# A first tile run alone up to its projection, and query projections over four PSUM banks, in a two-layer streaming encoder on eight cores

## Chip, cores and metric

The kernel runs on the 8 cores of one Trainium2 chip as one program. A core's number chooses its role. The metric is the device time in microseconds of the slowest core, as the median of the runs.

## The reference

Two layers of an encoder trunk run over 1024 new prompt tokens (eight tiles of 128) and 64 tokens of a running stream. What matters here is the start of a layer:

```python
u = rms_norm(h, norm_g) @ w_in                 # 1024 -> 3912 columns
(a_q, a_k, a_v, a_gate, i_q, i_k, i_w, r_q, r_k, r_v, r_gate) = split_cols(u)
q = rms_norm(a_q.reshape(B, T, N_HEADS, HEAD_DIM), q_norm_g)
k = rms_norm(a_k.reshape(B, T, N_KV_HEADS, HEAD_DIM), k_norm_g)
rel = relu(einsum('bqhd,bsd->bqhs', i_q, k_idx_all) * IDX_SCALE)
score = einsum('bqhs,bqh->bqs', rel, i_w * IDX_HEAD_SCALE)   # the 256 best keys are kept
```

Then attention over the 256 chosen keys, a retention branch with a state, two gated outputs and `w_out`, and a gated per-layer embedding follow.

## The kernel before

**Roles.** Each core takes whole tiles and computes what it needs of the layer by itself; no core waits for another. Core 0 does tiles 0 to 7 in the first layer and tile 7 in the second. Cores 1, 4, 5 and 6 have fewer tiles, core 2 the sample, cores 3 and 7 nothing.

**Numbers.** Each weight and each hidden value is split into two float16 halves. A product is three matmuls (high by high, high by low, low by high) for each of 8 blocks of 128 rows, so a `projection` (L381) is 24 matmuls of 512 columns, or of 328 for chunk 0, which holds keys, values, index keys and head weights (`kvi`). A weight's piece is one 128-row block of a chunk. SyncE loads it (`load_piece`, L348) into one of five staging buffers; ScalarE writes its high half (L353, counted by `whi`), VectorE (L360) or the pool (L367, L369) its low half, counted by `wlo` or `wlo_pool`. SyncE reuses a staging buffer when the piece five before has its low half.

**First stage of layer 0** (L443 to L762), one loop over the tiles `i` on each engine:

- SyncE: `hidden_in` loads x tile `i` (L501); then pieces, tables, and the keys' outputs.
- ScalarE: `square` (L538) sums a tile's squares; `hidden_high` (L394) writes the high half of the transposed tile; L567 copies the `kvi` projection of the tile before (`freed` of bank 0 or 1).
- Pool: `root` (L596, L598), the reciprocal root of the sum, and the keys' own roots (L619, L621).
- VectorE: `normed` (L644) scales a tile; `hidden_low` (L400); then the keys' squares, norms (L669 to L702, the last counted by `twice`) and one low half of a later chunk.
- TensorE: `hidden` (L718) transposes a tile in eight pieces over two of banks 2, 3, 4; `projection`; and `keys` (L733, L734) transposes the keys of the tile two before. At the end it projects the first index query (chunk 1), which the second stage takes up.

Each engine runs its own instructions strictly in the order written. A wait is for a semaphore. A stage is a `Block`: behind it all engines meet, and only then does any go on (`PEq L487` in the profile's rows).

**Second stage**: index scores (L2081, L2101), and at its end the attention queries 0 and 1 are projected ahead, into banks 0 and 1.

**Third stage** (L2122 to L2326): `STAGE3` is a list of 16 turns: query projections `aq` 0 to 7, then gate projections `ag` 0 to 7. In turn `q` TensorE projects (waiting for its bank to be freed by VectorE's L2271 or L2278) and then transposes query `q - 2` (L2323), for which it waits for `part_lo`, counted by VectorE's L2262 one turn later than L2271. VectorE also runs the search for the 256th score, two passes of it on ScalarE (L1083), the others itself (L1102, L1156). Behind the 16 turns, `project_ahead` makes two projections for the next stage.

The banks are dealt by a `Ring`: each `next()` gives the next bank in turn, with the number of its use. `rA` holds banks 0 and 1, `rT` banks 2 and 3.

## Time and profile before

| what | value |
|---|---|
| median of 3 runs | 1079.76 us (1077.5 to 1108.81) |
| profiled execution | 1074.94 us |
| its span, core 0 (the slowest) | 1073.1 us, mean granted TensorE clock 0.971 |
| TensorE busy (matmuls) | 932.5 us, 87% |
| VectorE / ScalarE / pool busy | 732.1 / 548.2 / 420.4 us |

PE is TensorE, PEld its weight loads, DVE VectorE, ACT ScalarE, POOL GpSimd and SP SyncE; a q behind a name is that engine's sequencer. Times count from the span's start, in us. A matmul's end is modelled.

### The profile page before, as it was taken

What the parts mean: (1) busy time and instruction counts of PE and PEld (TensorE: products, weight loads), DVE (VectorE), ACT (ScalarE), POOL (GpSimd) and SP (SyncE); (2) the same over time, 40 slices, a digit from 0 to 9 for tenths busy, and PEclk for the clock granted to TensorE, in tenths of its full rate; (3) what the DMA queues carried; (4) which work ended last, traced back from release to release, by engine and by line L of the source; (5) the groups of instructions that cost most, each with busy time, mean ns of one, the idle gap of its engine ahead of it and who ended that gap; (6) DMA issues with size and microseconds to landing.
All of it is one profiled execution on the core that took longest, in us unless ns stands there. A gap on an engine that the chain in (4) does not pass through costs nothing. (4 is left out here: it accounts for less than half of the span.)

```text
span 1073.1 us, 16377 instructions; the slowest of 8 cores (35.6 to 1073.1 us)
## 1 busy us (share of the span) xinstructions
PE 932.5 (87%) x5844; PEld 517.6 (48%) x5844; DVE 732.1 (68%) x1478; ACT 548.2 (51%) x1039; POOL 420.4 (39%) x573
## 2 busy tenths in 40 slices
PE   4869987999999999958888878997999979997985
PEld 3534433444455555535655545543555534443552
DVE  3765877686988878757888786524565757658552
ACT  4735755974134333337656665413343446784651
POOL 1850002631444444325323332102433537888290
PEclk9999998999999999978999999999999999998999
DMA  6522102331000001024323332206443222432120
GB/s 215 161 66 89 60 14 91 131 138 60 10 20 11 21 11 60 1 68 158 98 78 108 119 122 60 90 40 195 153 162 102 71 81 79 129 107 99 45 95 23
DMA packets 52826, 92.28 MB, mean 86 GB/s; under 512 B 8448, under 2 KB 18176, under 8 KB 52736
## 3 DMA queue, kind: packets, MB, share of 16 engines
q1 hardware_dynamic: 52320, 91.06, 25.8%
q8 instruction: 48, 0.79, 0.3%
q14 instruction: 42, 0.34, 0.1%
q10 hardware_dynamic: 416, 0.09, 0.0%
HBM read 74.35 MB, written 16.78 MB: 85 GB/s over the span
## 5 line engine op out<-in xcount | busy, mean ns | idle before, releaser
L381 PE MATMUL PS<-W,H 128*128 128x512 f16 (+1 forms) x2304 | 510.2, 377 | 18.4 <-DVE U L2271 9.3
L381 PEld LDWEIGHTS PS<-W,H 128*128 128x128 f16 x2304 | 224.0, 99 | 260.7 <-DVE U L2271 11.2
L1766 PE MATMUL PS<-W,H 128*128 128x512 f16 x552 | 127.2, 386 | 4.5 <-DVE H L400 2.7
L367 POOL TENSOR_SCALAR U<-U,cols 128x512 f32<-128x512 f32 (+1 forms) x84 | 75.7, 902 | 128.4 <-ACT W L353 127.1
L353 ACT ACTIVATE W<-U,cols 128x512 f16<-128x512 f32 (+1 forms) x168 | 113.9, 707 | 15.7 <-DMA U<-w_chunks 11.0
L369 POOL TENSOR_TENSOR W<-U,W 128x512 f16<-128x512 f32 x88 | 109.8, 1248 | 7.3
L1156 DVE TENSOR_SCALAR_CACHE_REDUCE KIT<-SC,cand,rank 128x384 bf16<-128x384 f32 (+1 forms) x124 | 107.8, 870 | 3.1
L1766 PEld LDWEIGHTS PS<-W,H 128*128 128x128 f16 x552 | 54.2, 99 | 69.7 <-issue 7.0
L360 DVE SCALAR_TENSOR_TENSOR W<-U,cols,W 128x512 f16<-128x512 f32 (+1 forms) x88 | 77.0, 892 | 8.3 <-ACT W L353 7.6
L3095 DVE SCALAR_TENSOR_TENSOR U<-PS,U 128x512 f16<-128x512 f32 (+3 forms) x96 | 52.8, 553 | 40.9 <-ACT U L2974 40.5
L2974 ACT ACTIVATE U<-PS 128x512 f16<-128x512 f32 (+3 forms) x96 | 46.2, 488 | 57.1 <-PE PS L3142 56.8
L1083 ACT ACTIVATE KIT<-SC,st 128x896 bf16<-128x896 f32 (+3 forms) x62 | 67.5, 1089 | 5.8 <-POOL st L1094 3.5
L3142 PE MATMUL PS<-ident,KIT 128*128 128x128 f32 x288 | 49.4, 281 | 16.8 <-DVE U L3095 13.0
L400 DVE SCALAR_TENSOR_TENSOR H<-PS,H 128x512 f16<-128x512 f32 x68 | 45.0, 684 | 13.1 <-ACT H L394 13.0
L2466 POOL TENSOR_TENSOR U<-U,cosT 128x1024 f32<-128x1024 f32 x8 | 18.8, 2355 | 89.3 <-DVE U L2512 89.3
L3158 PE MATMUL PS<-V,U 128*128 128x64 f16 x864 | 41.5, 194 | 12.1 <-DVE U L3048 12.1
L2937 ACT ACTIVATE KIT<-KIT,st 128x128 f32<-128x128 f32 (+7 forms) x64 | 49.3, 770 | 3.1 <-DVE st L3026 2.9
L3142 PEld LDWEIGHTS PS<-ident,KIT 128*128 128x128 f32 x288 | 35.3, 142 | 31.4 <-issue 13.1
L3018 DVE CUSTOM_DVE_ANT_0 KIT<-PS,SC 128x128 f32<-128x128 f32 (+7 forms) x64 | 47.9, 749 | 2.6 <-PE PS L3131 2.5
L3158 PEld LDWEIGHTS PS<-V,U 128*128 128x128 f16 x864 | 37.9, 99 | 21.5 <-DVE U L3048 14.2
L2427 ACT ACTIVATE U<-PS 128x512 f32<-128x512 f32 x8 | 4.8, 598 | 84.0 <-PE PS L381 84.0
L2247 POOL TENSOR_SCALAR st<-st 128x8 f32<-128x8 f32 x8 | 1.6, 199 | 117.6 <-DVE st L2267 117.6
(288 smaller groups left out, 1495.3 us busy)
## 6 DMA issues: line engine op xcount, KB each, us to landing
U<-w_chunks SPq DMA_DIRECT2D x176, 256.0 KB, 3.2
U<-x_prompt SPq DMA_DIRECT2D x16, 512.0 KB, 4.6
p_spill<-U SPq DMA_DIRECT2D x8, 512.0 KB, 4.8
h_spill<-U SPq DMA_DIRECT2D x8, 512.0 KB, 2.7
U<-h_spill SPq DMA_DIRECT2D x8, 512.0 KB, 4.6
KIT<-p_spill SPq DMA_DIRECT2D x8, 512.0 KB, 5.6
U<-w_kvi SPq DMA_DIRECT2D x16, 164.0 KB, 4.2
q_spill<-U SPq DMA_DIRECT2D x8, 256.0 KB, 3.5
```

What stands on the lines that cost most here:

```text
L353: nc.scalar.activation(hi, stage, ACT.Copy, scale=gain).then_inc(S("whi"), 1)
L360: nc.vector.scalar_tensor_tensor(lo, stage, gain, hi, ALU.mult, ALU.subtract).then_inc(S("wlo"), 1)
L367: nc.gpsimd.tensor_scalar(stage, stage, gain, 0.0, ALU.mult, ALU.add).then_inc(S("wscaled"), 1)
L369: nc.gpsimd.tensor_tensor(lo, stage, hi, ALU.subtract).then_inc(S("wlo_pool"), 1)
L381: last = nc.tensor.matmul(b.ap[0:r, 0:w], H16[:, x, k, here], slot[:, y, k, 0:w], start=k == 0 and x + y == 0, stop=k == KT - 1 and x == 1)
L1083: nc.scalar.activation(SIGNS[:, 0:length(t)], source(k), ACT.Sign, bias=bound(k), accum_out=tally(k)).then_inc(S("tally"), 1)
L1156: nc.vector.tensor_scalar(MARKS[:, 0:length(t)], tile_scores(j), cand[:, j:j + 1].bitcast(f32), rank[:, j:j + 1], ALU.is_ge, ALU.add, accu ...
L1766: last = nc.tensor.matmul(b.ap, H16[:, x, k, here], slot[:, y, k, :], start=starts and k == ks[0] and x + y == 0, stop=stops and k == ks[- ...
L2937: nc.scalar.activation(lg, lg, ACT.Exp, bias=NM[:, g % 4:g % 4 + 1], accum_out=DEN[:, 8 * (i % 2) + h:8 * (i % 2) + h + 1]).then_inc(S("pr ...
L3095: nc.vector.scalar_tensor_tensor(lo, src, P_SCALE, hi, ALU.mult, ALU.subtract).then_inc(b.freed, 1)
L3142: last = nc.tensor.transpose(b.ap[0:k, j * P:j * P + P], logits(g)[:, kt * P:kt * P + k], ident[:])
L3158: last = nc.tensor.matmul(o.ap[:, out], PT[m % 3][0:k, 512 * x + j * P:512 * x + j * P + P], V16[0:k, kt, y, at], start=kt == 0 and x + y ...
```

## The change

Four things are different.

1. In the first stage of layer 0, tile 1 waits. SyncE loads tile 0, then five pieces, tile 1, the other three pieces of chunk 0, and only then tile 2 and the tables. `square(1)`, `normed(1)` and `hidden(1)` stand behind the high half, the low half and the projection of tile 0 on their engines. (With one tile, as on core 2, there is no tile 1.)
2. TensorE waits for `wlo` piece by piece inside the first projection.
3. The first index query's projection stands ahead of the last tile's `keys`.
4. In the third stage `rA` holds four banks, 0, 1, 4 and 5, so turn `q` uses bank number `q % 4` of these. `project_ahead(j)` waits for the last of the turns with `n % 4 == j`.

```diff
--- before.py
+++ after.py
@@ -501,19 +501,20 @@
-                        for i in range(1 if layer and n_all > 1 else 0, min(2, n_all)):
-                            hidden_in(i)
-                        first = share(0)[:5]
-                        for n in first:
+                        hidden_in(0)
+                        for n in share(0)[:5]:
+                            load_piece(sp, n)
+                        if n_all > 1:
+                            hidden_in(1)
+                        for n in share(0)[5:]:
                             load_piece(sp, n)
                         for i in range(n_all + LAG + 1):
                             if i + 2 < n_all:
                                 hidden_in(i + 2)
                             if i == 0 and layer == 0:
                                 load_tables(sp)
-                            for n in share(i):
-                                if n not in first:
-                                    load_piece(sp, n)
+                            for n in share(i) if i else ():
+                                load_piece(sp, n)
@@ -539,8 +540,7 @@
-                        for i in range(1 if layer else min(2, n_all)):
-                            square(i)
+                        square(0)
@@ -551,7 +551,7 @@
-                                if layer and i == 0 and n_all > 1:
+                                if i == 0 and n_all > 1:
                                     square(1)
@@ -649,7 +649,7 @@
-                            if i + 1 < n_all and (i or not layer):
+                            if i and i + 1 < n_all:
                                 normed(i + 1)
@@ -657,7 +657,7 @@
-                                if layer and i == 0 and n_all > 1:
+                                if i == 0 and n_all > 1:
                                     normed(1)
@@ -737,21 +737,25 @@
                         hidden(0)
                         for i in range(n_all):
-                            if i + 1 < n_all and (i or not layer):
+                            if i and i + 1 < n_all:
                                 hidden(i + 1)
                             b = use["kvi", i]
                             for j in range(2):
                                 pe.wait_ge(use["T", i, j].freed, use["T", i, j].n + 1)
-                            if i == 0 and layer == 0:
-                                pe.wait_ge(S("wlo"), KT)
                             if b.n:
                                 pe.wait_ge(b.freed, b.n)
-                            projection(layer, b, tiles[i], 0, P).then_inc(b.filled, 1)
-                            if layer and i == 0 and n_all > 1:
+                            if i == 0 and layer == 0:
+                                for k in range(KT):
+                                    pe.wait_ge(S("wlo"), k + 1)
+                                    last = projection(layer, b, tiles[i], 0, P, (k,))
+                            else:
+                                last = projection(layer, b, tiles[i], 0, P)
+                            last.then_inc(b.filled, 1)
+                            if i == 0 and n_all > 1:
                                 hidden(1)
                             if i >= LAG:
                                 keys(i - LAG)
-                        for i in range(max(n_all - LAG, 0), n_all):
+                        for i in range(max(n_all - LAG, 0), n_all - 1):
                             keys(i)
@@ -760,6 +764,7 @@
                         b = first_use(1, 0)
                         projection(layer, b, searched[0], 1, P).then_inc(b.filled, 1)
+                        keys(n_all - 1)
@@ -2140,7 +2145,8 @@
-            rA, rT, _ = rings()
+            _, rT, _ = rings()
+            rA = Ring([bank[j] for j in (0, 1, 4, 5)], [ring_sems[j] for j in (0, 1, 4, 5)])
@@ -2294,7 +2300,7 @@
-                        w = [use[turn] for n, turn in enumerate(STAGE3) if n % 2 == j][-1]
+                        w = [use[turn] for n, turn in enumerate(STAGE3) if n % 4 == j][-1]
```

TensorE's queue at the start of the first stage, before (a row is a line, an operation, its tiles and what it waits for; L718 transposes, L381 projects; `a_hn` counts `normed` tiles, `a_freed` the low halves):

```order
L718 MATMUL PS<-ident,U 128x128 [waits a_hn,s_const]
L718 MATMUL PS<-ident,U 128x128 x7
L718 MATMUL PS<-ident,U 128x128 [waits a_hn]
L718 MATMUL PS<-ident,U 128x128 x3
L718 MATMUL PS<-ident,U 128x128 [waits a_freed2]
L718 MATMUL PS<-ident,U 128x128 x3
L381 MATMUL PS<-W_0,H_0 128x328 [waits a_wlo,a_freed3,a_freed2]
L381 MATMUL PS<-W_0,H_0 128x328 x23
```

The same place now (six more pairs like the second one are left out):

```order
L718 MATMUL PS<-ident,U 128x128 [waits a_hn,s_const]
L718 MATMUL PS<-ident,U 128x128 x7
L381 MATMUL PS<-W_0,H_0 128x328 [waits a_wlo,a_freed3,a_freed2]
L381 MATMUL PS<-W_0,H_0 128x328 x2
L381 MATMUL PS<-W_0,H_0 128x328 [waits a_wlo]
L381 MATMUL PS<-W_0,H_0 128x328 x2
...
L718 MATMUL PS<-ident,U 128x128 [waits a_hn]
L718 MATMUL PS<-ident,U 128x128 x3
L718 MATMUL PS<-ident,U 128x128 [waits a_freed2]
L718 MATMUL PS<-ident,U 128x128 x3
```

The eight transposes of tile 1 moved from ahead of the first projection to behind it, and the projection now has eight waits.

TensorE's queue at the end of the first stage, before (keys of tiles 6 and 7, then the query):

```order
L733 MATMUL PS<-ident,U 128x128 [waits a_freed3,a_twice,a_vki,a_kn]
L733 MATMUL PS<-ident,U 128x128
L734 MATMUL PS<-ident,U 128x128
L733 MATMUL PS<-ident,U 128x128 [waits a_freed4,a_twice,a_vki,a_kn]
L733 MATMUL PS<-ident,U 128x128
L734 MATMUL PS<-ident,U 128x128
L381 MATMUL PS<-W_0,H_0 128x512 [waits a_freed0,a_wlo_pool,a_wlo]
L381 MATMUL PS<-W_0,H_0 128x512 x23
L487 UNCONDITIONAL_BRANCH
```

Now:

```order
L733 MATMUL PS<-ident,U 128x128 [waits a_freed3,a_twice,a_vki,a_kn]
L733 MATMUL PS<-ident,U 128x128
L734 MATMUL PS<-ident,U 128x128
L381 MATMUL PS<-W_0,H_0 128x512 [waits a_freed0,a_wlo_pool,a_wlo]
L381 MATMUL PS<-W_0,H_0 128x512 x23
L733 MATMUL PS<-ident,U 128x128 [waits a_freed4,a_twice,a_vki,a_kn]
L733 MATMUL PS<-ident,U 128x128
L734 MATMUL PS<-ident,U 128x128
L487 UNCONDITIONAL_BRANCH
```

The query's 24 matmuls moved ahead of the last tile's three transposes.

TensorE's queue at the start of the third stage, before (`c_freed0` and `c_freed1` are VectorE's frees of banks 0 and 1):

```order
L381 MATMUL PS<-W_0,H_0 128x512 [waits c_freed0]
L381 MATMUL PS<-W_0,H_0 128x512 x23
L2323 MATMUL PS<-U 128x128 [waits c_both,c_part_lo]
L2323 MATMUL PS<-U 128x128 x7
L381 MATMUL PS<-W_0,H_0 128x512 [waits c_freed1]
L381 MATMUL PS<-W_0,H_0 128x512 x23
L2323 MATMUL PS<-U 128x128 [waits c_part_lo]
L2323 MATMUL PS<-U 128x128 x7
L381 MATMUL PS<-W_0,H_0 128x512 [waits c_freed0]
L381 MATMUL PS<-W_0,H_0 128x512 x23
```

Now (L2329 is what L2323 was):

```order
L381 MATMUL PS<-W_0,H_0 128x512 x24
L2329 MATMUL PS<-U 128x128 [waits c_both,c_part_lo]
L2329 MATMUL PS<-U 128x128 x7
L381 MATMUL PS<-W_0,H_0 128x512 x24
L2329 MATMUL PS<-U 128x128 [waits c_part_lo]
L2329 MATMUL PS<-U 128x128 x7
L381 MATMUL PS<-W_0,H_0 128x512 [waits c_freed0]
L381 MATMUL PS<-W_0,H_0 128x512 x23
```

Nothing moved; two projections lost their wait for a bank, and the later ones wait for the bank's use four turns before. The transposes between them wait as they did.

## Rows read from the trace of the kernel before

**Rows 1.** The cores' spans, and their mean granted clock.

```profile
core 0: 1073.1 us, clock 0.971
core 1: 957.7 us, clock 0.971
```

**Rows 2.** Core 0, third stage: length, busy us (count) by engine, clock, DMA.

```profile
159.10:263.10 104.00, 92.63 (x448) 42.12 (x448) 72.50 (x163) 71.18 (x124) 38.01 (x76) 0.95 0.30 102
```

**Rows 3.** Timeline to 26 us: start, us, engine, line, tiles, [idle before, releaser].

```profile
8.15 0.75 DVE L644 TENSOR_SCALAR U<-U,st 128x1024 f32<-128x1024 f32 x1 [0.27 <-POOL st L598]
...
10.30 2.44 DVE L360 SCALAR_TENSOR_TENSOR W<-U,cols,W 128x328 f16<-128x328 f32 x5
10.88 1.34 SPq L348 DMA_DIRECT2D U<-w_kvi  x3
...
15.50 1.49 ACT L353 ACTIVATE W<-U,cols 128x328 f16<-128x328 f32 x3 [4.66 <-DMA U<-w_kvi]
...
17.52 1.28 DVE L400 SCALAR_TENSOR_TENSOR H<-PS,H 128x512 f16<-128x512 f32 x2
...
19.17 6.04 PE L381 MATMUL PS<-W,H 128*128 128x328 f16 x24
...
25.25 0.45 ACT L567 ACTIVATE U<-PS 128x328 f32<-128x328 f32 x1 [4.20 <-PE PS L381]
```

**Rows 4.** VectorE in one tile (busy, count, clock, DMA); timeline of later tiles.

```profile
35.80:41.69 5.89, 5.22 (x14) 1.00 0.73 220
...
28.12 1.05 ACT L538 ACTIVATE U<-U 128x1024 f32<-128x1024 f32 x1
...
32.13 1.20 ACT L394 ACTIVATE H<-PS 128x512 f16<-128x512 f32 x2 [0.66 <-PE PS L718]
...
56.85 1.16 PE L718 MATMUL PS<-ident,U 128*128 128x128 f32 x8 [2.94 <-DVE H L400]
```

**Rows 5.** Timeline of the first stage's end.

```profile
71.72 0.41 PE L733 MATMUL PS<-ident,U 128*128 128x128 f32 x2 [3.47 <-DVE U L702]
...
73.16 0.47 DVE L683 SCALAR_TENSOR_TENSOR KP<-PS,cols,KP 128x256 f16<-128x256 f32 x1
...
79.40 0.60 ACT L1979 ACTIVATE U<-PS 128x512 f16<-128x512 f32 x1 [6.48 <-PEq L487]
...
80.85 0.62 PE L2081 MATMUL PS<-U 128*128 128x128 f16 x8 [1.75 <-DVE U L2039]
```

**Rows 6.** Third stage: its waits (us in total, times, longest); then its timeline.

```profile
DVE U L2271 <- POOL st L2249: 16.4, 8, 2.1
...
PE PS L381 <- DVE U L2271: 9.3, 7, 4.4
...
172.06 0.45 PEld L2323 LDWEIGHTS PS<-U 128*128 128x128 f16 x8 [2.18 <-DVE U L2262]
...
175.39 8.28 PE L381 MATMUL PS<-W,H 128*128 128x512 f16 x24 [2.71 <-DVE U L2271]
...
180.27 0.76 DVE L2262 SCALAR_TENSOR_TENSOR U<-U 128x256 f16<-128x256 f32 x2
...
217.52 0.75 DVE L2262 SCALAR_TENSOR_TENSOR U<-U 128x256 f16<-128x256 f32 x2
...
220.65 0.61 PE L2323 MATMUL PS<-U 128*128 128x128 f16 x8
```

**Rows 7.** Projections (L381) by stretch: length, busy (count) of PE, PEld; clock, DMA.

```profile
19.10:25.30 6.20, 6.04 (x24) 3.29 (x24) 1.00 0.41 152
...
63.80:67.40 3.60, 3.50 (x24) 2.27 (x24) 1.00 0.06 18
72.00:79.20 7.20, 7.03 (x24) 2.74 (x24) 0.76 0.09 24
81.20:86.70 5.50, 5.34 (x24) 2.31 (x24) 1.00 0.49 171
...
221.00:262.80 41.80, 41.60 (x192) 18.73 (x192) 1.00 0.23 80
```

**Rows 8.** The page's DMA issues, whole program: KB each, median us to landing.

```profile
U<-w_chunks SPq DMA_DIRECT2D x176, 256.0 KB, 3.2
```

## The prediction

> **What bounds the kernel now.** I read the cores' spans first [rows 1]. Core 0 spans 1073.1 us and the next core 957.7; the cores exchange nothing, so only core 0 counts, and the 115 us of slack on the others hide whatever the change does there. The profiled execution took 1074.94 us, 1.84 around the span; that is 4.8 under the median shown (1079.76), so I make the sum against 1074.94 and move the difference over.
>
> The windows by stage come next. The change touches the first stage, which ends where the second's first row stands (79.40) [rows 5], and the third (159.1 to 263.1) [rows 2]. Nothing else is in another order, and each stage ends in a barrier of all engines, so what the two stages gain or lose goes to the end one for one.
>
> The timeline of the first 26 us [rows 3] shows a chain: five pieces of weights are split, VectorE's first low half (one fifth of the 2.44 us row from 10.30) ends at 10.79, SyncE issues the last three pieces at 10.88 as their staging buffers come free, ScalarE idles 4.66 us for them until 15.50, VectorE ends tile 0's low half at 18.80 (17.52 + 1.28), and the projection runs from 19.17 to 25.21, copied out by 25.70.
>
> From there VectorE and the pool set the pace: from one tile's `normed` to the next is 5.89 us, in which VectorE is busy 5.22 [rows 4] and waits for the pool's roots the rest, while TensorE needs 3.50 for a projection [rows 7] and 1.2 for eight transposes [rows 4].
>
> The stage's end [rows 5]: TensorE is through with tile 6's keys at 68.25 (71.72 - 3.47), idles 3.47 us for tile 7's `twice`, then does these keys and only then the query projection, 7.03 us [rows 7] to 79.10. The next stage's first row is at 79.40.
>
> In the third stage TensorE waits for VectorE to free one of two banks: 9.3 us in 7 waits, the longest 4.4 (before 163.34), then 2.71 before 175.39, and 2.2 in the five others [rows 6]. It is the last engine there: its last row ends at 262.70 (221.10 + 41.60) [rows 7], VectorE's at 257.60.
>
> **First stage, the loads and the first projection.** The five first issues move up by one issue of an x tile (0.4). That alone is worth nothing, since ScalarE did not wait for these pieces. What matters is that `square(1)` and `normed(1)` are no longer ahead of the weights; VectorE's low halves began at 10.30, as `normed(1)` ended [rows 3], and can begin now when `normed(0)` is done, at 8.90 (8.15 + 0.75). ScalarE's first high half comes half a microsecond sooner than it did and is not the later of the two. One low half takes 2.44 / 5 = 0.49, so the first ends at 9.4 instead of 10.79. Pieces 5, 6, 7 are then issued at 9.5, 10.0 and 10.4.
>
> In the run before ScalarE had the first of them 4.6 us after issue, with x tile 2 and the tables ahead in the queue. Now they stand ahead of both. Bounds: 4.6 again (ScalarE resumes at 14.1, 1.4 earlier), and less than the program's median of 3.2 for a larger piece [rows 8], since they are smaller. I take 3.2, what congested the queue being behind them: 12.7, so 2.8 earlier, and 2.7 for the last of the three, the issues being now 0.5 apart. The low half of tile 0 ends at 16.1. TensorE starts at once (0.1 instead of 0.37 later, four transposes being gone from its queue): 16.2.
>
> The Trainium skill (DMA: Bandwidth & Descriptors, "Anatomy of one DMA — SWDGE (gpsimd) path") puts one transfer of the pool's own path at about 2.0 us plus bytes over 436 GB/s. As an estimate, that is 2.4 us for a piece and a head 0.8 us better; the row's 4.6 under load speaks against taking it whole.
>
> **Per-piece waits.** VectorE does all eight low halves and then both low halves of tile 0, in one queue, and TensorE waits for the latter before its first matmul. All eight counts are reached by then; the waits save nothing and cost nothing, being met beside matmuls of 0.25 us.
>
> The projection takes 6.04 us against 3.50 for the next [rows 7]: that is the pace of the lower clock for most of its matmuls, although the clock's column shows 1.00, as it does from the span's start. I leave it at 6.1 (6.6 if each of 24 matmuls takes 328 columns at 1.2 GHz), so it ends at 22.3, 2.9 earlier. Call that point E.
>
> **What the head costs.** Tile 1's transposes, halves and square ran under the first projection. Now the transposes follow E. From the like rows of later tiles [rows 4]: 0.7 of transposes until ScalarE's first row, 1.2 for its two rows, 1.05 and the read of the accumulator for `square(3)`, 1.2 in all, and 0.45 for the `kvi` copy. That copy ended 0.5 after E (25.70) and now ends 3.55 after. Everything that VectorE does next (L669, then the pool's roots, then L695, which began 2.05 after the copy) hangs on it. So 3.05 lost, 2.7 to 2.9 gained: +0.2, and with the second projection's later start +0.35. Bounds: -0.6 (landing at 2.4) to +2.1 (landing at 4.6, projection slow throughout). `normed(1)`, `normed(2)` and their squares now fall under the first projection, with x tile 2 issued near 10.9 and needed near 16.5. The tables, issued from 11.4 on, are needed at L695, near 28. These covers hold.
>
> **The query projection inside.** It starts when tile 6's keys are through, 68.3. Its weights are long split. TensorE was at full speed there (3.50 us for tile 7's projection) and does not idle first, so it takes 5.34 as the one at 81.3 [rows 7], to 73.65. Tile 7's `twice` is ready at 71.6, so its keys run at 73.7; from their start to the last VectorE row was 1.91 (71.72 to 73.63) [rows 5], so 75.6, and the barrier 0.3: 75.9 against 79.40. Gain 3.5, of which 1.7 is the clock.
>
> The granted clock fell after that 3.47 us of idling: 0.76 over the projection [rows 7]. The first transposes of stage two now come about 3.1 us after TensorE's last row, where it was 1.75 [rows 5]. A 2.94 us wait before 56.85 did not lower it [rows 4]. If it falls, stage two's first projection costs 1.7 more.
>
> **Four banks.** TensorE's third and fourth queries need no bank freed. The third starts at the stage's first moment, 159.3, at full speed: done 164.6 instead of 170.4. But the queue is in order, and next stand the transposes of query 0, whose halves VectorE writes after the `search_ranks` passes, until 172.0 [rows 6]. TensorE idles 7.4 us. The fourth runs 172.7 to 181.0 if as slow as the row of 8.28; query 1's halves end at 181.03. From then each turn is the transposes (0.61), waiting for `part_lo`, and a projection (5.35) which no bank holds up: 5.96 against VectorE's 6.2 on average (180.27 to 217.52 in six turns). VectorE's pace is its own and the pool's (eight waits, 16.4 us [rows 6]) and doesn't change. So TensorE keeps up with it, and query 7's transposes start at VectorE's 218.27 rather than 220.65, after a projection that waited for L2271. Gain 2.3, less 0.1 to 0.2 of handover: 2.15. After them the same 8 projections, 41.6 us, end at 260.5. VectorE's end, 257.60, had waits for these same projections in it and moves with them, so the stage still ends with TensorE.
>
> **Sum.** +0.35 - 3.5 - 2.15 = -5.3: 1069.6 for an execution like the profiled one, 1074.5 beside the median.
>
> **Rivals.** (a) The head gives what it seems to promise: if the later `kvi` copy is absorbed by waits further down the loop, 2.7 of gain remain: 1074.94 - 2.7 - 3.5 - 2.15, beside the median 1071.4. For it: VectorE waits for the pool in every tile. Against: these waits follow from the copy itself.
>
> (b) The banks give nothing, since another wait takes their place: `part_lo` already follows VectorE. Then 1076.6. Against: the last such row is 2.4 us ahead of the transposes.
>
> (c) Slower: the third stage's new idle time. The clock rows show that 2.71 us of waiting after a slow stretch already cost 2.9 us. After 7.4 us TensorE starts the fourth query at 1.2 GHz: 24 times 512 columns, 10.2 us. If it stays slow for one projection it reaches 182.9, and the following turns recover that. A second slow one puts query 7's transposes at about 224.7, already 3.7 later than before. With a third it is 9.2 later instead of 2.2 earlier, so the whole is 3.15 better in the first stage and 9.2 worse here: 1085.8. It decides from two slow projections on. Against: the slow rows of before turned fast within one projection (7.03, 8.28 rather than 10.2). The Trainium skill (TensorE: Matmul & The Clock Gate, "A second HAM failure mode: psum-queue depth-cycling") tells of bank cycling between whose groups short idles throttle the clock again and again. By that, (c) would be the outcome; the trace has turns with idles of 0.3 to 0.9 us at a granted 1.00.
>
> (d) The clock falls at stage two's start: 1.7 more, 1076.2.
>
> **How the numbers follow.** Forecast 0.60, (a) 0.10, (b) 0.12, (c) 0.06, (d) 0.12. The prediction is 1074.5. The range takes in (a) with the head's better end and the spread of 2.3 us between the two lower runs shown, 1068; and above (b), (d) and the head's worse end, 1074.5 + 2.1 + 1.7 + some of the spread, 1081. (c) stays out. Two per cent is 21.6 us, about what a measurement of this kernel can tell from no change: faster 0.01, within 0.97, slower 0.02.
>
> **What the profile after would show.** The last three `w_kvi` pieces issued near 9.5; ScalarE's row of three near 12.7; the first projection near 16.2 and the next 2.7 us behind its end; the `kvi` copy ending between 25.7 and 26.1; the 512-wide projection at 68 with 5.34 us, the stage's end near 76; in stage three a projection at its first moment, an idle of 7 us after it, the run of 192 matmuls 2 us earlier relative to the stage. I am wrong if VectorE's loop starts before 27 or after 30, if the last keys come later than 76, or if VectorE's turns in stage three change.

## The result, and the profile after

The changed kernel takes 1074.01 us (median of 22 runs), the kernel before 1081.41 (22 runs). The ratio is 0.9918, 95% interval 0.9891 to 0.9946. Both files were timed against each other once more: 0.9959, interval 0.9931 to 0.9986. The change makes the kernel faster, by 0.8% in the first series and by 0.4% in the second, within the two per cent that the prediction called no change; the forecast was 1074.5, a ratio of 0.9951, which only the second interval holds. Runs in which a whole die of the chip was slowed are left out of the ratios.

The cores of the changed kernel, beside [rows 1]:

```profile
core 0: 1072.8 us, clock 0.965
core 1: 952.3 us, clock 0.965
```

The profiled executions differ by 0.3 us only, 1074.94 before and 1074.67 after, although the changed stages are 6 us shorter. So the stages were measured apart, from one stage's first row to the next one's, in every profiled execution of this study. All in us; "copy" is where the first tile's `kvi` copy begins, "rest" all from stage four to the end, which is the same code in every kernel.

| kernel | copy | stage 1 | stage 2 | stage 3 | rest |
|---|---|---|---|---|---|
| before | 25.25 | 79.40 | 79.82 | 103.94 | 809.9 |
| before, again (same_before) | 25.79 | 79.64 | 79.82 | 103.96 | 816.0 |
| changed | 24.18 | 75.87 | 79.82 | 101.49 | 815.6 |
| changed, again (same_after) | 24.98 | 75.12 | 78.82 | 101.64 | 822.8 |
| two_banks | 25.06 | 75.25 | 81.75 | 104.02 | 812.7 |
| old_head | 27.20 | 77.13 | 79.82 | 101.59 | 812.3 |
| old_tail | 24.00 | 78.14 | 79.77 | 102.01 | 812.2 |
| one_wait | 24.06 | 74.19 | 81.11 | 101.69 | 812.0 |
| mid_transposes | 23.35 | 73.77 | 81.37 | 101.56 | 812.5 |
| keys_inside | 24.41 | 73.28 | 79.85 | 101.51 | 817.6 |
| late_one | 25.26 | 77.06 | 79.77 | 97.52 | 814.4 |
| late_two | 24.24 | 74.36 | 81.12 | 94.99 | 823.0 |
| best | 22.46 | 71.40 | 79.82 | 94.80 | 814.8 |

The rest varies by 13 us among executions of the same instructions. The profiled execution of before has the shortest rest of all thirteen; this hides 5.7 of the 6 us. One place of it, TensorE at the end of stage four, first before and then after (columns as in [rows 2]):

```profile
463.00:476.50 13.50, 5.73 (x40) 4.85 (x40) 5.76 (x9) 2.24 (x4) 1.22 (x3) 0.81 0.07 20
```

```profile
457.00:471.50 14.50, 8.27 (x40) 7.31 (x40) 5.01 (x8) 1.72 (x4) 1.21 (x2) 0.64 0.07 19
```

The same 40 matmuls took 5.73 us at a granted 0.81 and 8.27 at 0.64. Over the whole program, too, the two longest rests, 822.8 and 823.0 us, are those of the two lowest mean granted clocks of core 0, 0.951 (same_after) and 0.947 (late_two); the other eleven executions have 0.965 to 0.974. The total of one execution can't judge an edit of a few microseconds; the length of its own stage can.

**The head.** The changed kernel's timeline, to be laid beside [rows 3]:

```profile
8.22 0.75 DVE L644 TENSOR_SCALAR U<-U,st 128x1024 f32<-128x1024 f32 x1 [1.22 <-POOL st L598]
8.89 2.44 DVE L360 SCALAR_TENSOR_TENSOR W<-U,cols,W 128x328 f16<-128x328 f32 x5
...
9.47 1.28 SPq L348 DMA_DIRECT2D U<-w_kvi  x3
...
12.29 1.48 ACT L353 ACTIVATE W<-U,cols 128x328 f16<-128x328 f32 x3 [2.86 <-DMA U<-w_kvi]
...
14.31 1.28 DVE L400 SCALAR_TENSOR_TENSOR H<-PS,H 128x512 f16<-128x512 f32 x2
...
15.70 6.00 PE L381 MATMUL PS<-W,H 128*128 128x328 f16 x24 [4.64 <-DVE H L400]
21.54 1.47 PE L718 MATMUL PS<-ident,U 128*128 128x128 f32 x12
22.17 1.08 ACT L394 ACTIVATE H<-PS 128x512 f16<-128x512 f32 x2 [3.99 <-PE PS L718]
...
24.18 0.44 ACT L567 ACTIVATE U<-PS 128x328 f32<-128x328 f32 x1
...
24.24 3.50 PE L381 MATMUL PS<-W,H 128*128 128x328 f16 x24
...
26.69 0.31 DVE L695 TENSOR_TENSOR U<-U,st 128x128 f32<-128x128 f32 x1 [1.22 <-POOL st L621]
```

The reader is to see three things. The three last pieces are issued 1.4 us earlier and used 2.82 us after that instead of 4.62. The first projection starts 3.47 us earlier. And its copy, now behind the second tile's transposes and halves, comes 2.48 us after the projection's end (21.70) instead of 0.04, so 1.07 us of the gain are left at 24.18.

**The stage's middle and end**, beside [rows 4, 5]:

```profile
55.83 1.94 PE L718 MATMUL PS<-ident,U 128*128 128x128 f32 x8 [2.92 <-DVE H L400]
57.57 5.58 PE L381 MATMUL PS<-W,H 128*128 128x328 f16 x24
...
68.51 5.34 PE L381 MATMUL PS<-W,H 128*128 128x512 f16 x24
...
73.69 0.38 PE L733 MATMUL PS<-ident,U 128*128 128x128 f32 x2
...
75.10 0.48 DVE L683 SCALAR_TENSOR_TENSOR KP<-PS,cols,KP 128x256 f16<-128x256 f32 x1
...
75.87 0.60 ACT L1984 ACTIVATE U<-PS 128x512 f16<-128x512 f32 x1 [1.01 <-PEq L487]
...
77.32 0.62 PE L2086 MATMUL PS<-U 128*128 128x128 f16 x8 [3.14 <-DVE U L2044]
77.78 5.34 PE L381 MATMUL PS<-W,H 128*128 128x512 f16 x24
```

The query projection takes 5.34 us instead of 7.03 and begins 3.56 earlier; the last keys now stand behind it. The first two rows are a loss of this execution, and not of the change (one_wait, below, has the same wait without it): after the same wait as before (2.92 against 2.94) eight transposes took 1.94 us instead of 1.16 and the projection 5.58 instead of 3.50. The clock had fallen:

```profile
57.50:63.20 5.70, 5.70 (x28) 3.40 (x27) 4.58 (x9) 0.67 (x3) 2.89 (x5) 0.62 0.32 97
```

**Stage three**, beside [rows 6], its timeline and then its waits:

```profile
155.71 5.34 PE L381 MATMUL PS<-W,H 128*128 128x512 f16 x24 [0.33 <-PEq L1961]
...
168.44 1.03 PE L2329 MATMUL PS<-U 128*128 128x128 f16 x8 [7.39 <-DVE U L2268]
169.26 7.90 PE L381 MATMUL PS<-W,H 128*128 128x512 f16 x24
...
177.90 5.34 PE L381 MATMUL PS<-W,H 128*128 128x512 f16 x24
...
214.66 0.62 PE L2329 MATMUL PS<-U 128*128 128x128 f16 x8 [0.40 <-DVE U L2268]
215.12 41.60 PE L381 MATMUL PS<-W,H 128*128 128x512 f16 x192
```

```profile
DVE U L2277 <- POOL st L2255: 16.4, 8, 2.1
...
PE PS L2329 <- DVE U L2268: 9.9, 7, 7.4
```

The third query's projection runs at the stage's first moment, and then TensorE idles 7.39 us for query 0's halves, as forecast. The wait for a bank is gone from the table; one for the halves, of about the same total (9.9 against 9.3 us), stands in its place, but it ends earlier: from the stage's start to the run of 192 matmuls it is 59.4 us (215.12 - 155.69) instead of 61.9. VectorE's eight waits for the pool are 16.4 us as before.

### The profile page after: what moved, and what is told of

Same layout as the page of the kernel before. It is cut to its first block and busy times, and to the rows that moved or that the text cites. A ratio compares the mean times of both kernels' runs of the same rounds, so it can differ in the third digit from the quotient of the medians.

```text
span 1072.8 us, 16377 instructions; the slowest of 8 cores (35.7 to 1072.8 us)
## 1 busy us (share of the span) xinstructions
PE 936.4 (87%) x5844; PEld 520.9 (49%) x5844; DVE 731.8 (68%) x1478; ACT 547.9 (51%) x1039; POOL 419.2 (39%) x573
## 5 line engine op out<-in xcount | busy, mean ns | idle before, releaser
L381 PE MATMUL PS<-W,H 128*128 128x512 f16 (+1 forms) x2304 | 509.7, 377 | 11.8 <-DVE H L400 4.6
L381 PEld LDWEIGHTS PS<-W,H 128*128 128x128 f16 x2304 | 224.5, 99 | 252.6 <-issue 6.4
L3164 PE MATMUL PS<-V,U 128*128 128x64 f16 x864 | 41.6, 194 | 12.1 <-DVE U L3054 12.1
L394 ACT ACTIVATE H<-PS 128x512 f16<-128x512 f32 x68 | 38.4, 592 | 23.5 <-PE PS L718 7.4
```

What stands on the lines that cost most here:

```text
L381: last = nc.tensor.matmul(b.ap[0:r, 0:w], H16[:, x, k, here], slot[:, y, k, 0:w], start=k == 0 and x + y == 0, stop=k == KT - 1 and x == 1)
L3164: last = nc.tensor.matmul(o.ap[:, out], PT[m % 3][0:k, 512 * x + j * P:512 * x + j * P + P], V16[0:k, kt, y, at], start=kt == 0 and x + y ...
```

## The experiments

**The two files once more.** No edit; a measure of how far one execution and one series of runs can be trusted.

> The kernel before, unchanged, once more. The question is why the profiled execution of the changed kernel spans only 0.3 us less although its first three stages end 6.0 us earlier (257.18 against 263.16), while its fourth, fifth and the second layer's took 215.8, 261.1 and 338.7 us against 213.4, 259.2 and 337.4. Theory 1 (the profiled pair is chance: the later stages vary from run to run by when the granted clock falls): the same code shows lengths of the later stages that differ from the first profile of before by one to several us, and a span between 1073 and 1082. Theory 2 (the change does something to the later stages): this run repeats 213.4, 259.2 and 337.4 within 0.5 us. Either way the first stage ends at 79.4 and the third spans 103.9, within 0.2, if stages one to three are as fixed as the sum took them.

> The changed kernel, unchanged, once more, in five rounds. Theory 1 (the sum of the prediction, -5.3 us, and chance in the profiled pair): first stage to 75.9, third stage 101.5, later stages anywhere within some us of those of before, ratio about 0.995. Theory 2 (the change gains more than the sum, in the runs without a profile): ratio about 0.992 and lower, with a profile whose later stages are shorter than in the first profile of after by more than 3 us.

Measured: the kernel before against itself gives a ratio of 1.0003, interval 0.9976 to 1.0029; the changed kernel 0.9959, which goes with the first theory of same_after and not with the second. The stages repeat to 0.25 us before and to 1.0 after; the rest of the program does not (816.0 and 822.8 us). Stages one to three fell from 263.4 to 255.6, 7.8 us, where the first pair fell from 263.2 to 257.2.

Part of the 7.8 is the clock's. Stage two, which the change leaves alone, took 78.82 us in same_after instead of 79.82, and the place is a wait of 2.94 us near its end; the first row is same_after's, the second the changed kernel's:

```profile
135.22 6.54 PE L2106 MATMUL PS<-KIT,U 128*128 128x512 f16 x28 [2.94 <-ACT U L1997]
```

```profile
135.98 9.04 PE L2106 MATMUL PS<-KIT,U 128*128 128x512 f16 x32 [2.94 <-ACT U L1997]
```

From this row to the projection behind all 32 matmuls it is 7.90 us in the one and 8.88 in the other. With this 1.0 us taken off the second pair, and 1.6 for the fall near 56 us added to the first, an estimate of what the change is worth at an equal clock is 6.8 to 7.6 us.

**Two banks instead of four**, all else as changed.

```
-            rA = Ring([bank[j] for j in (0, 1, 4, 5)], [ring_sems[j] for j in (0, 1, 4, 5)])
+            rA, rT, _ = rings()
...
-                        w = [use[turn] for n, turn in enumerate(STAGE3) if n % 4 == j][-1]
+                        w = [use[turn] for n, turn in enumerate(STAGE3) if n % 2 == j][-1]
```

> The changed kernel with the third stage's query ring back on two banks. By the prediction's sum the first stage ends at 75.9 as with the change, and the third stage takes 103.9 us again, 2.2 more than the changed kernel's; query 7's transposes stand 61.4 us behind the stage's start instead of 59.0. Rival (the banks give nothing, since part_lo takes their place): the third stage takes 101.5 to 101.8 with two banks too.

Measured: stage three takes 104.02 us, as before the change, and TensorE waits for a bank again:

```profile
PE PS L381 <- DVE U L2277: 9.8, 7, 4.4
```

So the banks alone are worth 2.0 to 2.5 us (104.02 against 101.49 to 102.01 in the seven executions with four and the old order of the scores; old_tail has the 102.01, with an idle of 7.87 us for query 0's halves instead of 7.39). They are not empty, as rival (b) had it. In this run stage two took 81.75 us instead of 79.82; its first rows show why:

```profile
76.70 1.03 PE L2086 MATMUL PS<-U 128*128 128x128 f16 x8 [3.14 <-DVE U L2044]
77.53 7.87 PE L381 MATMUL PS<-W,H 128*128 128x512 f16 x24
```

The wait of 3.14 us is the changed kernel's, but here TensorE came out of it at the slow pace. That is rival (d), which did not happen in the changed kernel's own profile. (Near 138 us this execution's clock held as in same_after, so the slow start alone is worth 2.9 us.)

**The old head**: issue order, squares, `normed`, transposes and the single wait as before; the end of the stage and the banks as changed.

```
-                        hidden_in(0)
-                        for n in share(0)[:5]:
-                            load_piece(sp, n)
-                        if n_all > 1:
-                            hidden_in(1)
-                        for n in share(0)[5:]:
+                        for i in range(1 if layer and n_all > 1 else 0, min(2, n_all)):
+                            hidden_in(i)
+                        first = share(0)[:5]
+                        for n in first:
                             load_piece(sp, n)
...
-                            if i and i + 1 < n_all:
+                            if i + 1 < n_all and (i or not layer):
                                 hidden(i + 1)
```

> The changed kernel with the first tile's part undone: loads, squares, norms and transposes of tile 1 where they were, one wait for all eight low halves. Theory 1 (the head is a wash: what the earlier projection gains, the later kvi copy gives back): kvi copy ends near 25.7 against 24.6 with the change, and the stage's end comes within 1 us of 75.9, set by the query projection that starts once tile 6's keys are through. Theory 2 (the head is worth what the copy shows): the stage ends 1.1 us later than with the change, at 77.0.

Measured: the copy begins at 27.20 and the stage ends at 77.13, 2.0 us later than the changed kernel's second execution (24.98 and 75.12). The timeline of its head:

```profile
10.94 1.28 SPq L348 DMA_DIRECT2D U<-w_kvi  x3
...
17.50 1.03 ACT L353 ACTIVATE W<-U,cols 128x328 f16<-128x328 f32 x2 [6.67 <-DMA U<-w_kvi]
...
21.90 5.27 PE L381 MATMUL PS<-W,H 128*128 128x328 f16 x24
```

From issue to use the last pieces took 6.56 us here, 4.62 and 5.75 in the two profiles of before, and 2.6 to 3.3 in the ten with the new order (2.82 in the changed kernel). So the head is not a wash: the first theory is false, and 77.13 is what the second named. Over all executions the copy begins at 25.25, 25.79 and 27.20 with the old head and at 24.00 to 25.26 (24.5 on average) in the eight with the new one. The new head is worth 1 to 2 us on average, but single executions overlap, and how much it is depends on how late the old order's pieces happened to land.

**The old end of the stage**: tile 7's keys ahead of the query projection, the new head kept.

```
-                        for i in range(max(n_all - LAG, 0), n_all - 1):
+                        for i in range(max(n_all - LAG, 0), n_all):
                             keys(i)
...
                         projection(layer, b, searched[0], 1, P).then_inc(b.filled, 1)
-                        keys(n_all - 1)
```

> The changed kernel with the index query's projection behind the last tile's keys again. The prediction gave 3.5 us to this part, 1.7 of it by the clock. So TensorE idles about 3.3 us before the last keys, the projection of 512 columns takes 7.0 us again, and the first stage ends at 78.6 to 79.4 instead of 75.1 to 75.9. Rival (the move is worth only the idle, as the clock would have stayed up): the projection takes 5.3 and the stage ends near 77.3.

Measured: 78.14, a little below the 78.6 to 79.4 expected, with the wait and the slow projection of [rows 5, 7] back:

```profile
70.45 0.41 PE L733 MATMUL PS<-ident,U 128*128 128x128 f32 x2 [3.47 <-DVE U L702]
...
70.81 7.03 PE L381 MATMUL PS<-W,H 128*128 128x512 f16 x24
...
78.14 0.60 ACT L1984 ACTIVATE U<-PS 128x512 f16<-128x512 f32 x1 [6.48 <-PEq L487]
```

Against the kernel before, its copy is 1.25 us earlier and its stage 1.26 shorter: what the head gives the copy goes to the stage's end whole. Against one_wait, whose copy begins within 0.06 us of this one's and whose middle was as fast, the new end of the stage is worth 3.95 us (78.14 - 74.19).

**One wait for the weights** ahead of the first projection, in place of eight.

```
-                                for k in range(KT):
-                                    pe.wait_ge(S("wlo"), k + 1)
-                                    last = projection(layer, b, tiles[i], 0, P, (k,))
-                            else:
-                                last = projection(layer, b, tiles[i], 0, P)
+                                pe.wait_ge(S("wlo"), KT)
+                            last = projection(layer, b, tiles[i], 0, P)
```

> The changed kernel with one wait for all eight halves of the weights ahead of the first projection, in place of a wait for each. By the prediction the per-piece waits are worth nothing, since the last tile's halves are on hand before the matmuls reach it either way: the first projection starts within 0.3 us of the changed kernel's (15.7 to 17.3 from the start) and the keys-and-values copy begins within 0.3 us of 24.2 to 25.0. Rival: the halves of the weights on VectorE and GpSimd end last, and the waits let the projection start up to 2 us earlier; then without them it starts later than 17.5 and the copy begins after 25.5.

Measured: the projection starts at 15.90 and the copy at 24.06. The waits per piece are worth nothing, as forecast. Stage one ends at 74.19, 1.7 before the changed kernel's, and the timeline shows the cause:

```profile
55.61 1.16 PE L718 MATMUL PS<-ident,U 128*128 128x128 f32 x8 [2.92 <-DVE H L400]
```

The same wait of 2.92 us is followed by transposes at full speed. Without that fall of the clock the changed first stage takes 74.2 to 75.3 us (one_wait, late_two, same_after, two_banks).

**The second tile's transposes inside the first projection.** If the copy is late because twelve transposes and two rows of ScalarE follow the projection, they can stand behind its fifth k tile.

```
                                 for k in range(KT):
+                                    if k == 5 and n_all > 1:
+                                        hidden(1)
                                     pe.wait_ge(S("wlo"), k + 1)
```

> The changed kernel with tile 1's eight transposes inside the first projection, behind its fifth block of eight. By the prediction's head (the kvi copy stands behind tile 1's transposes, halves and square, which now follow the projection) the transposes delay the projection's end by 1.0 to 1.9 us from 21.7, but the copy follows it at once: the copy ends at 23.2 to 24.1 instead of 24.62, and the stage ends up to 1 us sooner. Rival (ScalarE's or VectorE's queue was the limit, not the order behind the projection): the copy ends at 24.6 or later.

Measured:

```profile
16.82 4.04 PE L381 MATMUL PS<-W,H 128*128 128x328 f16 x15 [5.62 <-DVE H L400]
20.70 1.04 PE L718 MATMUL PS<-ident,U 128*128 128x128 f32 x8
...
21.57 1.42 PE L381 MATMUL PS<-W,H 128*128 128x328 f16 x9
...
23.35 0.45 ACT L567 ACTIVATE U<-PS 128x328 f32<-128x328 f32 x1
```

The projection started 1.1 us later than the changed kernel's, but the copy began 0.8 earlier: 6.53 us behind the projection's start instead of 8.48 (7.7 to 8.7 in the eight executions with the new head and without this edit), and 0.36 behind its end (22.99) instead of 2.48. With the transposes inside, the projection took 6.17 us from start to end (5.2 to 6.2 in the eight). The stage ended at 73.77, although the middle had the fallen clock (transposes of 1.94 us), so the delay of the copy behind the transposes is what eats the head's gain.

**The first query's scores later.** TensorE's idle 7.39 us stands there because query 0's transposes come third in its queue. One and two turns later it has projections to do until then, and four banks give it room.

```
-                        if 2 <= q <= n_own + 1:
-                            u = q - 2
+                        later = 4 if n_own > 3 else 2
+                        if later <= q <= n_own + later - 1:
+                            u = q - later
```

> The same with the transposes one turn later (query u behind projection u + 3). By the theory of the idle at the first part_lo TensorE has one projection less to catch up with, so the third stage takes about 5 us less than the changed kernel's 101.5: 96 to 97. By the rival (VectorE bounds) it takes the same as with two turns, 99 or more.

> The changed kernel with the third stage's query transposes two turns later in TensorE's queue (query u behind projection u + 4 instead of u + 2), for cores with four or more tiles. With four banks three projections can then run before VectorE's first part_lo. Theory (the 7.4 us of idling at the first part_lo is what holds the four banks down): no idle of over 3 us at the stage's start, all projections at the full clock, TensorE held from query 6 on by the bank that L2271 frees four turns before, and a third stage of 93 to 96 us instead of 101.5, ending with VectorE or TensorE; ratio against the kernel before near 0.987. Rival (VectorE bounds the stage by itself): its passes and its waits for the pool end at the same place, and the stage takes 99 us or more.

Measured: stage three takes 97.52 us with one turn and 94.99 with two (101.49 with none). late_two's timeline:

```profile
155.50 15.70 PE L381 MATMUL PS<-W,H 128*128 128x512 f16 x72 [0.33 <-PEq L1961]
...
173.08 5.35 PE L381 MATMUL PS<-W,H 128*128 128x512 f16 x24 [1.43 <-DVE U L2277]
...
182.09 8.15 PE L381 MATMUL PS<-W,H 128*128 128x512 f16 x24 [2.70 <-DVE U L2277]
```

Three projections run in one piece, and no idle of over 3 us is left. The clock had been expected to hold throughout and did not: after the wait of 2.70 us a projection took 8.15. The stage's length hardly shows it: best, below, had 5.35 us after the same wait (2.71) and a stage of 94.80 us. late_one still has two waits of 3.40 and 3.21 us. That VectorE bounds the stage at 99 us or more is false. The later scores were not run with two banks, so how much of the 9 us needs the four is open. Timed, late_two has 1071.95 us and a ratio of 0.9889, interval 0.9839 to 0.9939. Its stage three is 9 us shorter than before the change, of which the single profile shows nothing at the end, having one of the two longest rests (823.0).

**The last keys inside the query projection.** They are ready while it runs (tile 7's `twice` ends at 71.95 in the changed kernel, the projection at 73.85).

```
-                        projection(layer, b, searched[0], 1, P).then_inc(b.filled, 1)
+                        projection(layer, b, searched[0], 1, P, range(6))
                         keys(n_all - 1)
+                        projection(layer, b, searched[0], 1, P, range(6, KT)).then_inc(b.filled, 1)
```

> The changed kernel with the last tile's key transposes moved once more: behind the sixth of the eight k tiles of the query projection instead of behind the whole of it. If the changed order leaves TensorE idle for too long at the start of stage two (3.14 us against 1.75 before) because the keys' transposes end 1.3 us later than the VectorE chain could have had them, then the first stage ends 0.5 to 1.1 us earlier (about 74.8 to 75.4 from the start), TensorE's wait there is back at 1.7 to 2.0 us, and the first projection of stage two takes 5.34 us. Rival: the end of the first stage is set by TensorE's own work, in which this moves nothing; then the end stays at 75.1 to 75.9 and the wait at 3.1. Second rival: the keys are not ready by then (their VectorE step ends late) and TensorE waits inside the projection, its length 6 us or more; the end is unchanged.

Measured:

```profile
67.22 4.05 PE L381 MATMUL PS<-W,H 128*128 128x512 f16 x18
...
71.11 0.38 PE L733 MATMUL PS<-ident,U 128*128 128x128 f32 x2
...
71.43 1.46 PE L381 MATMUL PS<-W,H 128*128 128x512 f16 x6
...
72.52 0.47 DVE L683 SCALAR_TENSOR_TENSOR KP<-PS,cols,KP 128x256 f16<-128x256 f32 x1
...
74.73 0.62 PE L2087 MATMUL PS<-U 128*128 128x128 f16 x8 [1.84 <-DVE U L2045]
75.19 5.34 PE L381 MATMUL PS<-W,H 128*128 128x512 f16 x24
```

From the query projection's start to the stage's end it is 6.06 us; it was 7.36, 7.35 and 7.36 in the changed kernel's two executions and in one_wait. So 1.3 us are gained, where 0.5 to 1.1 had been expected; the end at 73.28 is lower than expected for a second reason, the middle at full speed. The wait at stage two's start is 1.84 us and the clock holds. Both rivals fell.

**All three together.**

> Three moves on top of the changed kernel: the second tile's transposes inside the first projection (behind five of eight k tiles), the last tile's keys inside the query projection, and the first query's scores of stage three two turns later. If the gains add up: first stage ends at 73.0 to 74.0 (changed kernel 75.1 to 75.9), stage two takes 79.8 because the clock has no fall at its start, stage three 95.0 (changed kernel 101.5). That is 8 to 9 us less than the changed kernel, so about 1066 where the changed kernel has 1074, and a ratio to the kernel before of 0.985 to 0.989. Rival: what stage three saves is given back in stage four by a lower granted clock, as the late start alone gave a median of 1071.95, only 2 to 3 us under the changed kernel; then this gives 1069 to 1071 and a ratio of 0.989 to 0.992.

Measured: 1062.57 us, ratio to the kernel before 0.9845, interval 0.9795 to 0.9895, somewhat better than the 1066 and 0.985 to 0.989 expected; whether it reaches two per cent these runs do not tell. Stages one to three take 246.0 us, 17.1 less than before and 11.2 less than with the change alone; 1.55% of 1082 us is 16.8. Stage one came out at 71.40, below the 73.0 expected: the copy begins at 22.46, and the clock held after the wait in the stage's middle (eight transposes in 1.16 us). In stage three the granted clock stayed full:

```profile
151.22:246.02 94.80, 88.00 (x448) 41.01 (x448) 71.98 (x164) 70.11 (x124) 40.09 (x76) 1.00 0.34 112
```

The rival, that the gain of stage three is paid back later (1069 to 1071), is not borne out.

## Why the prediction was right or wrong

The total was right (1074.01 for 1074.5), and that it was met to half a microsecond is partly luck. The forecast took its 5.3 us from 1079.76, the median of three runs, where 22 runs gave 1081.41, so the medians are 7.4 us apart. The sum was on the small side in the traces too: stages one to three show 6.0 and 7.8 us in two pairs. Its steps did less well than the total.

**The head: wrong in sign.** Forecast +0.35 (a loss), the copy to end between 25.7 and 26.1, VectorE's loop not to start before 27. It ended at 24.62, L695 began at 26.69, by which the prediction had said that it would be wrong, and old_tail shows 1.26 us gained at the stage's end. That is also outside the bounds of -0.6 to +2.1. Both terms were mis-sized. The gain: the projection ended at 21.70 and not 22.3, 3.5 us earlier instead of 2.7 to 2.9; 0.4 of that is the pieces' landing, 2.82 us in this execution for the 3.2 taken (over ten executions 2.6 to 3.3, so the value was fair). The loss: the copy was to lie 3.05 us further behind the projection's end and lies 2.44 (2.48 against 0.04). The 0.7, 1.2 and 1.2 us were rows of tiles in the middle of the stage, set end to end; here ScalarE's first half starts 0.47 us after the projection's end and the copy 2.01 after that. Besides, the old order's landing of 4.62 us was the shortest of three, so the same edit is worth more against a usual execution. For its landing the prediction also named the Trainium skill (DMA: Bandwidth & Descriptors, "Anatomy of one DMA — SWDGE (gpsimd) path"), by which an estimate of 2.4 us came out; these pieces, which SyncE issues, took 2.6 to 3.3.

**The waits per piece: right**, by one_wait.

**The query projection inside: right in mechanism, small in size.** The length of 5.34, the start near 68, the keys at 73.7 and the end at 75.9 all came out as forecast; the worth was 3.95 us and not 3.5. That the end was met at 75.87 is partly chance, since a head better by about 1.4 us than forecast was cancelled by a fall of the clock at 55.83, worth 1.6 (from the copy to the query projection 44.33 us in the changed kernel, 42.77 in one_wait).

**Four banks: right.** 2.45 us for 2.15 (2.0 to 2.5 against two_banks), with the idle of 7.4 where it was said, one slow projection behind it, and the run of 41.6 us.

**The rivals.** (a), the head keeps its whole gain, is false: of the 3.5 us 1.1 were left at the copy, so the truth lies between it and the forecast. (b) is false by two_banks. (c) is false: one projection after the long idle was slow (7.90 us), the next took 5.34. The rule of the Trainium skill cited with it (TensorE: Matmul & The Clock Gate, "A second HAM failure mode: psum-queue depth-cycling") does not bite here: five more turns with waits of up to 0.94 us in them kept 5.34. (In the working of (c), 224.7 is 4.05 us behind 220.65 and not 3.7; nothing hangs on it.) (d) was priced at 1.7 us and cost 1.4 to 2.9 where it came; its chance was set far too low. After a wait of 3.13 or 3.14 us at stage two's start the clock fell in four of eight executions (two_banks, one_wait, mid_transposes, late_two), and stage two took 81.1 to 81.8 us instead of 79.8; with a wait of 1.75 or 1.84 it fell in none of five. If the longer wait is what lets it fall, as thirteen executions suggest and do not prove, the changed order costs about 0.9 us on average by this, which keys_inside gets back.

**The spread** between executions comes mostly from the rest of the program, and the clock has a part in it: the rows of the end of stage four show it at one place, and the two longest rests have the two lowest mean granted clocks. What makes it fall in one execution and not in another was not settled.

## What to carry to other kernels

When a change is smaller than the spread of the program, measure the stage it touches, and compare two executions only where the rows say that the clock was the same. When an early start is bought by putting other work behind it, look for who stood on that work: here the copy behind the transposes took back two thirds of the head's 3.5 us, and putting the transposes inside the projection gave 1 to 2 us of it back. A larger ring of buffers is worth little while the engine's queue still holds a waiting instruction early: the banks alone gave 2.0 to 2.5 us, the same banks with the scores two turns later 9.

## What the runs showed of the hardware

- A wait of the same length lets TensorE's clock fall in one execution and not in the next. Of thirteen executions with a wait of 2.92 to 2.94 us between 54 and 59 us, eight came out with eight transposes in 1.16 or 1.17 us, three with 1.94, two between. After the wait of 2.93 or 2.94 us that ends between 131 and 140 us the clock held from the start in two of thirteen. The Trainium skill (TensorE: Matmul & The Clock Gate, "What's actually happening") says that the number of slow matmuls at a kernel's start varies from run to run; here what follows a wait inside the program varies too.
- A wait of 3.47 us (3.81 in one) ahead of the query projection was followed by a slow one, 7.03, 7.03 and 6.35 us, in all three executions that had it.
- The same pieces of 164 KB took 2.6 to 3.3 us from issue to use when issued ahead of the third x tile and the tables, and 4.6 to 6.6 when issued behind them, only 1.4 us later (ten executions and three). Which of the loads ahead of them does it was not tried.
- The profile's clock column shows 1.00 while the first projection runs at 6.0 us instead of 3.5, in the first 22 us of both kernels; the durations are to be trusted there, not the column. same_after's first projection took 5.23 us at a shown 1.00 and old_head's 5.27 at a shown 0.66. The changed kernel's stretch of it:

```profile
15.60:21.80 6.20, 6.10 (x27) 3.58 (x28) 1.51 (x2) 1.33 (x4) 1.47 (x4) 1.00 0.95 292
```
